# Neighbourhood attention: the bias tables' transfers issued by GpSimd instead of the sync engine

## The edit

GpSimd issues the 32 loads of tables, on its own DMA queue, where the weights go. Per layer, the first pair's two tables are issued ahead of the weights of pair 1, the second pair's once the former layer's stores have landed, and those of pairs 2 to 7 one at a time ahead of the first and of the second product of a pair, behind the same wait on VectorE. The sync engine issues none.

```diff
@@ GpSimd, na(l)
             pool.wait_ge(p_y, l - 1, NT - 1, 1)
+            tables(l, 0)
             for i in (1, 0, 3, 2):
                 na_weights(l, i, 1)
             stored(l - 1)
+            tables(l, 1)
             e.memset(E[:, :, 832:896], 0.0).then_inc(*g_pad(l))
             for p in range(NP):
                 for g in range(G):
                     if g == 0 and 1 <= p < NP - 1:
                         pool.wait_ge(p_prj, l, "g", p - 1, G - 1)
                         na_weights(l, 2, p + 1)
+                    if g < 2 and 1 <= p < NP - 1:
+                        pool.wait_ge(v_m, l, p * T - 1, 1)
+                        tables(l, p + 1, [g])
...
+        def tables(l, p, heads=range(2)):
+
+            for hp in heads:
+                i = 2 * (p % 2) + hp
+                e.dma_start(out=tab[:, i, :], in_=natab[l // 2, 2 * p + hp]).then_inc(*d_tab[i](l, p, by=16))
@@ sync engine, na(l)
             gate_bias(l)
-            tables(l, 0)
             stored(l - 1)
-            tables(l, 1)
             for p in range(NP):
                 for i in range(T):
-                    if i in (2, 7) and 1 <= p < NP - 1:
-                        sp.wait_ge(v_m, l, p * T - 1, 1)
-                        tables(l, p + 1, [i // 7])
                     n = p * T + i
...
-        def tables(l, p, heads=range(2)):
-
-            for hp in heads:
-                i = 2 * (p % 2) + hp
-                e.dma_start(out=tab[:, i, :], in_=natab[l // 2, 2 * p + hp]).then_inc(*d_tab[i](l, p, by=16))
```

## What the kernel has to compute

```python
q, k, v, g = jnp.split(h_lat @ w_in, 4, axis=-1)              # 16 heads of 64
...
bias = rpb[:, row_off[None, :, None], col_off[:, None, :]].reshape(H, GRID_W, kh * kw)
s_loc = jnp.einsum('bhqd,bhqkd->bhqk', q_r, k_g) + bias
s_ctx = jnp.einsum('bhqd,bhcd->bhqc', q_r, kc)
p = jax.nn.softmax(jnp.concatenate([s_loc, s_ctx], -1).astype(jnp.float32), axis=-1).astype(v.dtype)
...
y = (from_heads(o) * jax.nn.silu(g)) @ w_out
x = layer_norm(ALPHA * x + gt_l * y, ln_g[i], ln_b[i])
```

## Where the time went without the edit

| | |
|---|---|
| median of 3 executions | 2687.13 us (2681.44 to 2691.67) |
| profiled execution, its own time | 2687.68 us |
| its span, slowest core | 2685.8 us |
| spans of the 8 cores | 2646.7 to 2685.8 us |
| busy PE, DVE, ACT, POOL | 77%, 61%, 55%, 38% of the span |
| DMA queue q1 (sync engine, ScalarE) | 606480 packets, 326.96 MB, 55.2% of 16 engines |
| DMA queue q0 (GpSimd) | 22848 packets, 37.96 MB, 9.6% of 16 engines |

### Profiler output for the unedited kernel

How to read it: one execution, slowest core, us unless ns; L and a number is a source line. 1 busy time by engine, 2 the same in 40 slices (tenths; PEclk the granted TensorE clock), 3 DMA queues, 4 the chain that set the end, 5 groups by cost and what they waited for, 6 DMA issues and landing times.

```text
span 2685.8 us, 61412 instructions; the slowest of 8 cores (2646.7 to 2685.8 us)
## 1 busy us (share of the span) xinstructions
PE 2070.6 (77%) x19536; PEld 1421.0 (53%) x19536; DVE 1642.4 (61%) x3620; ACT 1464.5 (55%) x3202; POOL 1027.5 (38%) x963
## 2 busy tenths in 40 slices
PE   6868788768788888886767787886677888888674
PEld 5546566534455655565435565665444555556531
DVE  2345556559556666665793455565695566667566
ACT  3446566634456666665444465666344566667532
POOL 1236565658311101111674355656573111111148
PEclk9888888878899999996888888988798999999787
DMA  9544453444589999988744435435445899999954
GB/s 295 131 104 78 107 105 80 99 125 165 146 143 171 175 167 168 165 146 131 177 157 124 107 75 113 103 81 100 131 161 148 150 155 162 146 159 162 143 146 156
DMA packets 631226, 373.11 MB, mean 139 GB/s; under 512 B 563136, under 2 KB 563456, under 8 KB 630912
## 3 DMA queue, kind: packets, MB, share of 16 engines
q1 hardware_dynamic: 606480, 326.96, 55.2%
q0 software_dynamic: 22848, 37.96, 9.6%
q10 hardware_dynamic: 1584, 4.29, 0.5%
HBM read 219.32 MB, written 36.70 MB: 95 GB/s over the span
## 4 chain that ended last, share of the span: by engine, by line
PE 28%; DMA 21%; DVE 16%; issue 14%; SPq 9%; POOL 6%; ACT 5%; DVEq 1%; ACTq 0%; POOLq 0%
DMA arena<-arena 15%; SPq L1625 5%; PE psum L585 5%; PE psum L681 4%; PE psum L673 3%; PE psum L592 3%; DMA xt<-xt 2%; DVE xt L1290 2%; DVE bst L1293 2%; PE psum L759 2%; ACT arena L978 2%; DVE t L1255 2%; PE psum L786 2%; POOL xt L1371 2%; PE psum L741 2%
## 5 line engine op out<-in xcount | busy, mean ns | idle before, releaser
L978 ACT ACTIVATE arena<-t,nm 128x832 bf16<-128x832 f32 (+1 forms) x544 | 512.8, 943 | 376.2 <-DVE nm L1250 160.2
L1250 DVE CUSTOM_DVE_ANT_0 t<-psum,arena 128x832 f32<-128x832 f32 x416 | 390.0, 974 | 195.7 <-PE psum L741 165.8
L1512 POOL TENSOR_TENSOR arena<-arena 128x512 bf16<-128x512 f32 (+1 forms) x72 | 86.9, 1206 | 1007.1 <-DVE arena L1226 974.6
L759 PE MATMUL psum<-arena 128*128 128x64 bf16 (+1 forms) x3520 | 225.8, 199 | 145.4 <-DMA arena<-arena 142.5
L592 PE MATMUL psum<-arena,hT 128*128 128x256 bf16 x2304 | 304.7, 294 | 27.0 <-DVE lnb L1113 22.6
L786 PE MATMUL psum<-arena,UT 128*128 128x512 bf16 x1120 | 266.2, 398 | 46.2 <-DMA UT<-arena 22.4
L759 PEld LDWEIGHTS psum<-arena 128*128 128x128 bf16 (+1 forms) x3520 | 175.2, 100 | 225.3 <-issue 183.0
L681 PE MATMUL psum<-arena,hT 128*128 128x128 bf16 x4480 | 294.3, 228 | 0.0
L681 PEld LDWEIGHTS psum<-arena,hT 128*128 128x128 bf16 x4480 | 271.6, 103 | 26.6 <-issue 17.0
L673 PE MATMUL psum<-hT,arena 128*128 128x512 bf16 (+1 forms) x1216 | 283.5, 384 | 0.2 <-ACT arena L944 0.2
L592 PEld LDWEIGHTS psum<-arena,hT 128*128 128x128 bf16 x2304 | 237.2, 105 | 80.2 <-issue 34.4
(11 more groups left out here) (133 smaller groups left out, 3657.4 us busy)
## 6 DMA issues: line engine op xcount, KB each, us to landing
adaW<-ada_w SPq DMA_DIRECT2D x81, 512.0 KB, 4.5
xs<-arena SPq DMA_DIRECT2D x54, 512.0 KB, 2.9
arena<-natab SPq DMA_DIRECT2D x32, 640.0 KB, 6.1
xt<-xs SPq DMA_DIRECT2D x35, 512.0 KB, 3.9
lnb<-rope SPq DMA_DIRECT2D x32, 512.0 KB, 5.2
xt<-xt SPq DMA_DIRECT2D x128, 128.0 KB, 3.8
arena<-na_w_in POOLq DMA_DIRECT2D x64, 256.0 KB, 5.8
arena<-arena SPq DMA_TRANSPOSE x624, 4.1
```

Source lines behind the costliest of these rows:

```text
L759: ins = e.matmul(ps[6][:, o:o + 64], lhsT=PT[0:m, 3 * hp + (n - 1) % 3, c * 128:(c + 1) * 128], rhs=V[p % 2][0:m, v, hp * 64:hp * 64 + 64] ...
L978: e.activation(out=E[:, 2 * hp + (n + 1) % 2, 0:cols], in_=Sx[:, hp, 0:cols], func=AF.Exp, scale=-1.0, bias=nm[:, (n + 1) % T, hp:hp + 1], ...
L1250: e.tensor_tensor_reduce(out=Sx[:, hp, c0:c0 + m], in0=S[hp][:, c0:c0 + m], in1=tab[:, 2 * (p % 2) + hp, tc:tc + m], scale=-1.0, scalar=3. ...
```

## Measured

The kernel now needs 1.0% more time.

The changed kernel takes 2719.48 us (median of 4 executions, 2703.66 to 2743.62), the kernel before 2685.73 us beside it. The ratio is 1.0104, with a 95% interval of 1.0055 to 1.0154: slower by about 1%, where 2672 us had been forecast. The ratio leaves out the execution of 2743.62 us, in which four of the cores ran at a granted clock of 0.80 of full speed against 0.88 in the others.

What follows compares the result with a forecast made beforehand. The prediction took transposing DMAs and sync engine time in the two neighbourhood layers as the bound. From 2687 us it took 12 for sync time and 5 for queueing, and added 2 for a later limit: 2672 us, range 2645 to 2696.

Steps and rivals of the forecast that it cites:

- transposing DMAs hold the largest share: In the neighbourhood layers' chain, 800 to 1000 us: transposes in flight hold 41.1%, the sync engine's issue of them 14.4%.
- the term of 12 us: Sync engine, neighbourhood layers: 24 table issues of 0.74 us go, 18 us; two thirds counted, as it also awaits ScalarE.
- the queueing behind a table: Transposes issued behind a table wait 1.2 us less, 24 times, 28 us; 5 us counted, as the DMA engines stay shared.
- 24 x (0.74 + 1.2): Sync engine time plus transpose queueing per table, for 24 tables in six head pairs of two layers; 18 and 28 us.
- GpSimd's time and the tables' lateness: GpSimd has time between products and tables most of a head pair to land; 6 or even 12 us there cost nothing.
- The way to the other side: Tables on their own queue alternate with transposes, several each about 0.5 us later: 2700 us; slower by over 0.5% given 0.14.

## Review

### Why the prediction was wrong

The main cause of the slowdown is the move to GpSimd's queue itself. With only the first table of each pair moved there, near its old moment, the kernel took 1.0041 of the time before (1.0015 to 1.0067), and 7.3 us more in the mean of its cores (4.5 to 10.1). With all tables there and the weights kept apart from the second table it took 1.0079 (1.0050 to 1.0108); the change as a whole 1.0104 (1.0055 to 1.0154), 22 to 30 us in the mean of the cores. The other part is the moment: with the sync engine still issuing, but the second table some 4 us earlier and so together with the weights of k, the kernel took 1.0020 (0.9994 to 1.0045), and 7.5 us more in the mean of the cores (4.8 to 9.8). That is a quarter to a third of the loss. What is left, 8 to 15 us, is put down to the second table's queue by subtraction; no run moved that table alone at its old moment. The intervals overlap, so the shares are rough.

How the queue costs time is shown in part. In layer 3 a table on GpSimd's queue does get in front of transposes: in the 6 us from the issue of a second table 670 of their packets began, against 1260 with the same table at the same distance from the weights on the sync engine's queue. But with the first table moved the pairs lost 4.6 us in layer 1, where hardly any packets were displaced (1134 against 1192), and 1.0 us in layer 3 (664 against 1119). So this is not the whole of it, and the rest stays open.

- That transposing DMAs hold the largest share of a neighbourhood layer's chain of waits was right: 41.1% of it from 800 to 1000 us before and 44.6% after.
- That the sync engine would save 0.74 us at each of 24 tables, 18 us, with 12 us of it in the end: the tables' issues went away, and the share of the chain from 800 to 1000 us that the issues of transposes hold fell from 14.4% to 10.2%. Nothing of it reached the end, so the term of 12 us failed too. With the change the issues of the transposes took 608 us in the middle pairs instead of 589 us, 19 us more, and ate up what was freed. With only the first tables moved they took 589 us as before, half of the tables' issues were gone, and the kernel was still slower.
- That the queueing behind a table would shrink, counted with 5 us of 28: this step failed. It went the other way. With only the first table moved, the three transposes issued next behind it took 7.2, 6.4 and 5.2 us to land, before 7.0, 6.2 and 5.2 us, and the one issued just ahead of it 4.5 instead of 4.0 us (means of the middle pairs of both layers). The transposes behind a table gained nothing, and those ahead of it lost a shelter: on the sync engine's own queue none of the 183 in flight at 96 first tables landed behind the table's last packet, with the tables on GpSimd's queue 14 of 159 did.
- That the 24 tables cost 24 x (0.74 + 1.2), some 46 us in all, part of it hidden: too much. Without those 24 loads the kernel took 0.9912 of the time (0.9879 to 0.9944), 24 us. The forecast gain of 15 us was two thirds of all there was, for a change that moved the bytes and left them.
- That the change would leave the moments as they were went unsaid and was wrong. GpSimd issues the second table 0.6 us ahead of the weights of k; the sync engine had issued it 3.9 us behind the nearest weights. One burst of table and weights shuts the transposes out for some 4 us (1, 0, 3 and 14% of the engines) instead of two shorter times some 5 us apart (14% at the weights, 2 and 23% at the table), and in layer 3 the first transpose of the tile concerned takes 7.4 us to land instead of 5.7. Alone, on the sync engine's queue, this cost 0.2% of the slowest core's time and 7.5 us in the mean of the cores; part of the delay comes back, as the next tile's transposes land the sooner (5.3 instead of 5.8 us).
- That GpSimd's time and the tables' lateness cost nothing was right as far as the trace shows: on the slowest core no engine waits for a table or for these weights.
- The way to the other side that was named, tables taking turns with transposes from a queue of their own and each transpose about 0.5 us later, comes nearest. Its direction came true, with a cost of 28 us (1.04% of 2687 us) where 13 us had been put on it, but the delays around a first table were 0.2 to 0.5 us for three transposes only, and the moment of the second table was not in it. Slower by over 0.5% was given 0.14.

The clock has a part in it: the granted clock of the middle pairs went from 0.95 to 0.93 in layer 1 and from 0.96 to 0.94 in layer 3, and TensorE's busy time there rose by 8.2 and 5.4 us with the same matmuls. The middle pairs grew by 14.7 and 11.2 us, so about half of that is matmuls that took longer, with more of them at the lower of the two clocks, 1.2 GHz. That the waits made by the transfers brought the clock down was not tried.

The Trainium skill says in DMA: Bandwidth & Descriptors, Queues, rings and completion order, that each DMA engine goes round the queues that have work, a whole packet at a time. The trace agrees in direction: a table's packets took 200 ns and a transpose's 18 ns (medians), and with both queues loaded the transposes had 6.8% of the engines in one stretch of 4 us. With the table on the transposes' own queue they had as little in its first microsecond, 3%, so the taking of turns alone doesn't explain the loss. The same page, SWDGE vs HWDGE vs iDMA, gives plain transfers to the sync engine or ScalarE and leaves to GpSimd those that cast or accumulate; this table is plain f32, and the measured ratio of 1.0104 points the same way.

What stays open: why the kernel with the first tables alone moved loses its time in layer 1 (pairs 1 to 7 497.2 us, before 492.6) and hardly in layer 3 (429.4, before 428.4), what the second table's queue costs at its old moment, and how the loss splits between waits and clock, which was read from busy times and not tried.

### What to carry to other kernels

A transfer that nobody waits for still has a price where a small, frequent transfer ends the waits: the question is not only who has time to issue it but also which packets it will pass. Here a shared queue kept it behind the urgent ones issued ahead of it: none of them landed behind a table's last packet. Before bulk loads are moved, take them out altogether: without its 24 loads this kernel took 24 us less, which a rearrangement of them can hardly beat. And see what the new issuer was already sending at that moment, as its loads and the moved ones then go out as one burst. Moving loads away from one neighbour can also bring them to another: with the tables moved 5 us away from GpSimd's weights, on the sync engine, they came within 0.4 us of that engine's 512 KB loads in one layer, and the kernel took 1.0051 of the time (1.0028 to 1.0075).

### What the runs showed of the hardware that was not expected

- Transposes of 256-byte packets are all but shut out while a 640 KB load passes: 1 to 3% of the engines' time in its first microsecond on either queue.
- A table issued 2.2 to 2.7 us behind a weight load on GpSimd's queue, with the weights still in flight, cost more (ratio 1.0164, 1.0130 to 1.0199) than the two issued 0.6 us apart (1.0104); the transposes of tiles 6 and 7 then took up to 9.8 us to land in the mean of a head. No run tells why.
- The issue of a transpose takes 1.2 us of the sync engine in the median, but up to 4.2 us in the kernel before and 4.7 us with the change. The sum over 408 of them rose from 589 to 608 us when all tables went to GpSimd, and to 602 us when the sync engine issued the second table together with GpSimd's weights. With only the first tables moved it stayed at 589 us, and with all tables on GpSimd's queue but the weights kept apart from the second it was 584 us, so the longer issues go with the burst of table and weights and not with the queue.
